# Two unread products ahead of every quad's down products in a hierarchical MoE decoder trunk

### What does this kernel compute?

```python
def hierarchical_moe(h, w_grp, b_grp, w_exp, b_exp, w_gate, w_up, w_down):
    ...
    y = jnp.zeros_like(xt)
    for e in range(N_EXPERTS):
        he = jax.nn.silu(xt @ w_gate[e]) * (xt @ w_up[e])
        y = y + combine[:, e:e + 1] * (he @ w_down[e])
    return y.reshape(shp)
```

### What does the change do?

`keep_warm` makes products of the identity with a constant 128 x 384 mask into a bank; nobody reads them, and the next product that starts in the bank overwrites them. The kernel before uses it in four places. The change adds a fifth: in `downs`, behind the wait for the bank and for the copy of the transposed middle activations, and ahead of the waits for the four down matrices, two such products go to the first bank of the down products. The second sweep is left as it was.

```diff
                 def downs(q):
                     bs = ready_at(pe, pl, [f"yd{q}_{f}" for f in range(NH)], [f"ht{q}"])
+                    if pl.repeat is None:
+                        keep_warm(bs[0], 2)
                     w = [unit(landed(("down", q, e, 0)), FF // P, D) for e in range(QUAD)]
                     for f in range(NH):
```

### What does the profiler show before the change?

How to read it: one execution, slowest core, us unless ns; L and a number is a source line. 1 busy time by engine, 2 the same in 40 slices (tenths; PEclk the granted TensorE clock), 3 DMA queues, 4 the chain that set the end, 5 groups by cost and what they waited for, 6 DMA issues and landing times.

```text
span 931.6 us, 12718 instructions
## 1 busy us (share of the span) xinstructions
PE 831.5 (89%) x5224; PEld 522.2 (56%) x5224; DVE 325.4 (35%) x800; ACT 185.1 (20%) x451; POOL 36.9 (4%) x69
## 2 busy tenths in 40 slices
PE   7999999999999887876989999999999996686767
PEld 7888545686575544533545466458747562353332
DVE  3999994112242112111122247211214330122014
ACT  4201013312221001000013336331212210101013
POOL 3200000000000000000000006300000000000000
PEclk9999999999999899889999999999998997988888
DMA  9797344534559999999996950454433999999993
GB/s 310 216 355 248 115 156 136 180 136 191 195 202 422 411 420 421 411 421 413 421 397 217 370 187 1 158 222 141 168 108 148 400 382 421 421 421 422 422 421 149
DMA packets 75418, 264.45 MB, mean 284 GB/s; under 512 B 9134, under 2 KB 34736, under 8 KB 50780
## 3 DMA queue, kind: packets, MB, share of 16 engines
q1 hardware_dynamic: 75134, 262.91, 73.2%
q10 hardware_dynamic: 222, 0.68, 0.3%
HBM read 262.53 MB, written 1.05 MB: 283 GB/s over the span
## 4 chain that ended last, share of the span: by engine, by line
PE 67%; DMA 25%; DVE 3%; ACT 2%; issue 1%; POOL 1%; SPq 1%; POOLq 0%; ACTq 0%; DVEq 0%
PE bank L1737 15%; DMA ring<-in_moe_w_down_dram 12%; DMA ring<-in_moe_w_up_dram 12%; PE bank L1725 10%; PE bank L1965 7%; PE bank L1774 6%; PE bank L2001 5%; PE bank L1942 3%; PE bank L2016 2%; PE bank L2135 2%; PE bank L1930 1%; PE bank L2110 1%; PE bank L1919 1%; PE bank L2157 1%; PE bank L1844 1%
## 5 line engine op out<-in xcount | busy, mean ns | idle before, releaser
L1965 PE MATMUL bank<-ring,scratch 128*32 128x256 f32 x1840 | 132.3, 419 | 39.8 <-DMA ring<-in_moe_w_up_dram 30.6
L1965 PEld LDWEIGHTS bank<-ring,scratch 128*32 128x32 f32 x1840 | 68.2, 120 | 100.3 <-DMA ring<-in_moe_w_up_dram 41.0
L1737 PE MATMUL bank<-ring,hT 128*128 128x512 f32 x256 | 110.6, 592 | 0.0
L2001 PE MATMUL bank<-ring,scratch 128*32 128x512 f32 x512 | 69.3, 690 | 38.1 <-DMA ring<-in_moe_w_down_dram 28.2
L1297 DVE SCALAR_TENSOR_TENSOR scratch<-scratch,prmT 128x256 f32<-128x256 f32 x232 | 97.2, 493 | 0.0
L1737 PEld LDWEIGHTS bank<-ring,hT 128*128 128x128 f32 x256 | 48.6, 190 | 59.6 <-issue 58.8
L881 ACT ACTIVATE scratch<-bank 128x512 f32<-128x512 f32 (+3 forms) x82 | 42.8, 524 | 179.3 <-PE bank L2001 96.9
L1508 DVE TENSOR_TENSOR scratch<-scratch,bank 128x256 f32<-128x256 f32 x16 | 6.7, 421 | 176.8 <-ACT scratch L1045 143.3
L1523 DVE TENSOR_TENSOR h<-h,bank 128x512 f32<-128x512 f32 x64 | 44.0, 687 | 61.2 <-PE bank L2016 60.7
L1942 PEld LDWEIGHTS bank<-scratch,xhat 128*128 128x128 f32 x512 | 58.9, 192 | 7.6 <-issue 6.2
L2001 PEld LDWEIGHTS bank<-ring,scratch 128*32 128x32 f32 x512 | 19.9, 124 | 75.6 <-issue 72.7
(11 more groups left out here) (224 smaller groups left out, 892.6 us busy)
## 6 DMA issues: line engine op xcount, KB each, us to landing
ring<-in_moe_w_gate_dram SPq DMA_DIRECT2D x64, 1024.0 KB, 13.6
ring<-in_moe_w_down_dram SPq DMA_DIRECT2D x64, 1024.0 KB, 16.4
ring<-in_moe_w_up_dram SPq DMA_DIRECT2D x51, 1024.0 KB, 18.6
ring<-in_xa_wkv_dram SPq DMA_DIRECT2D x16, 1024.0 KB, 13.6
ring<-in_conv_w_in_dram SPq DMA_DIRECT2D x8, 1024.0 KB, 10.3
ring<-in_xa_wq_dram SPq DMA_DIRECT2D x8, 1024.0 KB, 7.6
ring<-in_xa_wo_dram SPq DMA_DIRECT2D x8, 1024.0 KB, 6.3
kv<-in_moe_w_up_dram SPq DMA_DIRECT2D x6, 1024.0 KB, 6.7
```

The lines of the kernel that those rows point to most:

```text
L1737: ins = mm(b[:, :], lhsT=src[:, k, t * P:(t + 1) * P], rhs=unit(u0 + k // 4, 4, HALF)[:, k % 4, :], start=(k == 0), stop=(k == KD - 1))
L1965: ins = mm(b[e * SLOTS:(e + 1) * SLOTS, half * FF:(half + 1) * FF], lhsT=xg[:, k, q * QUAD + e, :], rhs=w[e][:, k, :], start=(half == k == ...
L2001: ins = mm(bs[f][e * SLOTS:(e + 1) * SLOTS, :], lhsT=hmidT[:, c, e * SLOTS:(e + 1) * SLOTS], rhs=w[e][:, c, f * HALF:(f + 1) * HALF], star ...
```

### How fast was the old version?

| what | value |
|---|---|
| median of 3 runs | 933.45 us (932.9 to 935.47) |
| the profiled execution, its own time | 933.37 us |
| its span in the trace | 931.6 us |
| mean granted clock of TensorE | 0.954 |
| PE busy | 831.5 us, 89% |
| PEld, DVE, ACT busy | 522.2, 325.4, 185.1 us |
| mean DMA rate | 284 GB/s |

### What did the forecast say?

The prediction took transfers of the experts' matrices to bound the kernel where the change acts. Stage ends alone counted: -0.5 us in layer 0, -0.6 and +1.4 in layer 1, sum +0.3, giving 933.8 us, range 931.2 to 936.3.

### What happened to the run time?

Run time stayed within half a per cent, up by 0.3%.

The change makes the kernel slower: the ratio to the kernel before is 1.003 (95% interval 1.0017 to 1.0042), which at 933.45 us is +2.8 us, between 1.6 and 3.9. The medians of ten runs each are 936.24 and 934.28 us, 1.96 us apart; the ratio is an estimate of its own and not their quotient. The prediction was 933.8 us, no change beyond 0.3%, with a range from 931.2 to 936.3.

A forecast was written before the change was run, and what follows sets the result against it.

The forecast's parts named there:

- the transfers are queued far ahead, so nothing comes of it inside a stage: Middle of a stage: two added products per quad, 1.4 us, fall into waits for matrices and cost nothing.
- The other places inside a stage: Mid-stage turns: quad 0's pair falls into waits up to 5.96 us, quad 1's shrinks a 1.86 us gate-matrix wait.
- The end of layer 0: Layer 0's last turn: down products start 1.2 us later but take 3.64 instead of 5.34 us, net about -0.5 us.
- The end of layer 1: Layer 1's last turn: quad 0's warmer products give -0.6 us, quad 1's openly standing pair costs +1.4 us.
- the repair: End of layer 1, quad 0: pair early in the 5.96 us wait, down products from 5.93 to 5.34 us, -0.6 us.
- The rival for the slower side: Both ends stay cold, quad 1's pairs paid in full, a further cold stretch on the path: 936.5 us; slower chance 0.16.

### Why was the prediction wrong?

The prediction said 933.8 us, no change. The change measured +2.8 us (1.6 to 3.9).

**The step that failed: "the transfers are queued far ahead, so nothing comes of it inside a stage".** It was read from a late stretch of layer 1's stage, where the transfers ran at 423 GB/s with a DMA share of 1.02, and was carried to all turns but the ends. It does not hold in the first turn of layer 1, and this is the main cause of the measured outcome. When that stage begins, the ring of 12 matrices is full (from 710 to 716 us the transfers moved 0 GB/s) and TensorE is behind the transfers, not ahead: the down products start there without a wait for a matrix, and each quad's down products give back the four ring slots that the next four matrices are waiting for. Around that point, from 736 to 752 and from 752 to 756 us, the transfers fall to 390 and 186 GB/s before the change, to 314 and 164 after it. Every pair in front of those down products holds the release back by 1.46 us, and since the stream took as long from there to the last turn as before (153.00 and 152.93 us), nothing made up for it. The time from the stage's first gather product to the issue of the gate matrices behind that turn went from 40.97 to 43.98 us. With the pairs in that turn alone the kernel was 2.4 us slower (0.7 to 4.0), with four products instead of two there 6.2 us (3.9 to 8.4), and with the same four added products moved behind the second quad's down products, where the slots are free already, -0.3 us (-1.6 to 1.1). Without the two pairs of that turn, the change came to +1.1 us (-0.3 to 2.4). The intervals overlap a little, the stretches in the traces do not: it took 40.96 to 40.97 us in the five profiled kernels without products in front of those down products, 43.98 and 43.99 with pairs and 46.56 with four products.

The trace of the kernel before had what was needed: the DMA share by short stretches over the whole stage shows the dip, and the first turn's down products name no transfer as what they waited for, unlike the first ones of the later turns. The second sign alone would not do: layer 0's first turn shows it too (idle times of 0.52 and 1.32 us, no transfer named), with no such dip.

**The other places inside a stage: right in the main.** In later turns the pairs went into waits for matrices. The 1.86 us wait for a gate matrix vanished in the late turn, and the late stretch kept 422 GB/s. In layer 0's first turn the transfers fell no lower than 378 GB/s before and 344 after (in stretches of 4 us from 276 to 324 us), and that whole stage changed by -0.40 us, its end included.

**The end of layer 0: right against a cold clock only.** The forecast was a start 1.2 us later, down products of 3.64 instead of 5.34 us, and -0.5 us net. They took 3.64 us, and the stage took 229.03 instead of 229.43 us. With pairs at this end three executions started the last down products 221.9 to 222.2 us after the stage's first gather product, and the stage took 229.03, 229.32 and 229.07 us. Without pairs in this layer five started them after 220.5 to 220.8 us. In three of the five the products took 5.34 us, and the stage 229.43, 229.57 and 229.41 us; in the other two, both of a later set of runs, they took 3.64 us without any pair, and the stage 227.74 and 227.58 us. So the pairs cost about 1.4 us of start and give back 1.7 us only in an execution whose clock would have fallen: about 0.3 us gained against the cold ones, 1.3 to 1.7 us lost against the warm ones. The forecast took the cold clock of its one trace as given; what decides it in an execution was not settled.

**The end of layer 1: the pair about right, the repair too large.** The last quad's pair was put at +1.4 us; alone it measured +1.6 us (0.1 to 3.0) and stood for 1.46 us in the trace. Against it the forecast set -0.6 us, down products of quad 0 in 5.34 instead of 5.93 us behind a pair and a rest of the wait. Over the executions with that pair they took 5.34, 6.47 and 6.46 us, over those without it 5.93, 5.99, 6.46, 6.50 and 6.41 us: a mean of 6.09 against 6.26, less than the spread of either. In the two cold cases 3.8 and 3.9 us of idle time lay between the pair and the products; in the third it was 2.21 us, since the up products ahead had run slower (5.28 instead of 3.64 us). The Trainium skill says the same of such waits in "TensorE: Matmul & The Clock Gate", section "HAM oscillation — how this bites in real kernels": a wait for the next operand that is too long takes the clock down again, so that each burst of products starts cold. The trace agrees: 6.46 us for products that take 3.64 us warm. The same page of the Trainium skill, in its part 1, "The HAM clock gate", adds that the moment of the change varies from run to run, and the spread of 5.93 to 6.50 us for the same products agrees, behind waits of 5.96 to 6.10 us in the five executions without that pair.

**The sum.** +3.0 in the first turn of layer 1, -0.4 in layer 0 (against a cold clock at its end), +0.9 to +1.5 at the end of layer 1 give +3.5 to +4.1 us, in the upper part of the measured 1.6 to 3.9 or just above it; the 0.7 to 1.3 us that this sum is over the measured +2.8 stay open. The profiled execution shows only +1.0 us, because it ran 2.23 us faster between the stages (214.76 against 216.99 us). Of this, 1.69 us lie between the start of layer 1's router products and the first gather product (10.91 against 12.60 us), where the clock fell less. It need not be the change's doing: with added products only behind the down products of layer 1, so with layer 0 untouched, the same stretch took 214.40 us. Whether the pairs at the end of layer 0 shift it a little on average was not settled. The three executions with them had 214.76, 214.72 and 215.91 us, the five without 216.99, 216.50, 216.61, 214.40 and 215.18.

**The rival for the slower side: its price roughly right, its reason mostly wrong.** It named 936.5 us for cold clocks at both ends, pairs paid in full and a further cold stretch on the path. The measured median is 936.24 us, and the last pair of layer 1 was paid in full, but the clock was higher after the change (0.966 against 0.954), and the main loss was a late release of buffers. That the price came near was luck.

### What carries over to other kernels?

In this kernel unread products to keep the clock were free only where TensorE waited for something that its own work does not release; look at each turn for itself, the first one above all, where the buffers are full and the transfers wait for TensorE. Read the DMA share in short stretches: a dip is a reason to suspect that whatever stands ahead of the next release is on the path, as it was here, even where the transfers bound the stage as a whole. Work that must be added there belongs behind the release, where the same four products cost -0.3 instead of +2.4 us; and a pair followed by a wait of 3.8 us did not keep the clock for what came after it (6.47 us for products that take 3.64 us warm). Before paying for warmth, look at more than one profiled execution: at the end of layer 0 the products ran warm without a pair in two of five.

### What did the runs show of the hardware?

The clock also fell where TensorE hardly stood idle, and not in each execution. In front of layer 1's stage come router products of 36 columns behind an idle time of 0.39 us, then six unread products; the first row is of the kernel before, the second of the kernel with four products behind the release:

```profile
703.41 6.91 PE L1693 MATMUL bank<-causal,ident 128*128 128x384 f32 x12
```

```profile
703.75 4.12 PE L1693 MATMUL bank<-causal,ident 128*128 128x384 f32 x12
```

The same six products take 6.91 or 4.12 us, and both kernels are the same up to that point. The granted clock from 704 to 710 us was 0.58 in the first, mostly the lower level of 1.2 GHz, and 1.00 in the second, 2.4 GHz. In the eight profiled executions the six products took 6.91, 6.77, 6.76, 5.67, 5.51 and three times 4.12 us. Part of the difference goes into a wait for VectorE behind them (0.86 us in the warm case): from the start of the router products to the first gather product it is 12.60 against 10.36 us, 2.24 of the 2.6 us by which the stretch between the stages differs between the two (216.99 and 214.40 us). That is nearly as large as the effect that was to be measured: a single pair of profiles showed +1.0 us where the timed runs say +2.8.
